# Asking for an expert's weight piece only when the piece ahead of the last one has landed

**Profile.** The page is one execution under the profiler, slowest core; times in us unless marked ns, Lnnn a source line. Parts: engine busy times, 40 slices in busy tenths (PEclk is TensorE's granted clock), DMA queues, the critical chain, the costliest instruction groups (busy, mean ns, idle before and its releaser), DMA issues. The chain is left out here.

```text
span 2788.7 us, 41920 instructions
## 1 busy us (share of the span) xinstructions
PE 2480.9 (89%) x12467; PEld 2038.4 (73%) x12468; DVE 1785.2 (64%) x2232; ACT 1292.5 (46%) x1558; POOL 741.7 (27%) x668
## 2 busy tenths in 40 slices
PE   7989998999899899996997968699999999999991
PEld 5767877877787787784775857588778777787780
DVE  3346887788778865553654548567667668566745
ACT  3243354345334533332432214267667667666650
POOL 2002222222222212120000222244444445444443
PEclk9999999999999999998998989899999999999995
DMA  3312222321222223225355231689989999989943
GB/s 103 75 42 68 59 46 49 81 61 46 54 69 54 54 69 84 79 58 192 125 163 198 92 102 61 241 278 306 292 263 304 298 295 333 286 280 289 347 95 142
DMA packets 241811, 427.62 MB, mean 153 GB/s; under 512 B 24808, under 2 KB 148712, under 8 KB 241710
## 3 DMA queue, kind: packets, MB, share of 16 engines
q1 hardware_dynamic: 208894, 342.31, 38.9%
q0 software_dynamic: 32816, 83.96, 11.8%
HBM read 366.68 MB, written 93.51 MB: 165 GB/s over the span
## 5 line engine op out<-in xcount | busy, mean ns | idle before, releaser
L59 PE MATMUL dn_pj<-x_hi,dn_hi 128*128 128x512 f32 x1024 | 438.3, 428 | 3.8 <-DVE dn_lo L916 2.1
L61 PE MATMUL dn_pj<-x_hi,dn_lo 128*128 128x512 f32 x1024 | 410.2, 401 | 0.0
L60 PE MATMUL dn_pj<-x_lo,dn_hi 128*128 128x512 f32 x1024 | 409.1, 399 | 0.0
L1000 DVE SCALAR_TENSOR_TENSOR uc_half<-u_in,par,uc_half 128x512 f32<-128x512 f32 x480 | 383.2, 798 | 13.1
L59 PE MATMUL gu_ps<-e_hi,xg_hi 128*128 (+1 forms) x752 | 313.4, 417 | 0.0
L2383 DVE TENSOR_TENSOR e_lo<-e_raw,e_hi (+1 forms) x128 | 292.9, 2289 | 27.6 <-ACT e_hi L2323 27.3
L2224 POOL DMA_INDIRECT y_acc<-y_block,idx_scatter x98 | 190.2, 1941 | 437.2 <-DMA y_acc<-y_block,idx_scatter 313.7
L61 PE MATMUL gu_ps<-e_hi,xg_lo 128*128 (+1 forms) x752 | 297.5, 396 | 0.0
L60 PE MATMUL gu_ps<-e_lo,xg_hi 128*128 (+1 forms) x752 | 296.6, 394 | 0.0
L2323 ACT ACTIVATE e_hi<-e_raw (+1 forms) x128 | 245.2, 1917 | 50.6 <-PEq L84 33.8
L1139 POOL TENSOR_TENSOR a_lvl<-a_t,lvl_mask 128x512 f32<-128x512 f32 x112 | 167.8, 1514 | 349.4 <-PE dn_a L678 221.2
(11 more groups left out here) (366 smaller groups left out, 5129.7 us busy)
## 6 DMA issues: line engine op xcount, KB each, us to landing
e_raw<-in_w_gate_e_dram SPq DMA_DIRECT2D x128, 512.0 KB, 5.5
e_raw<-in_w_up_e_dram SPq DMA_DIRECT2D x128, 512.0 KB, 7.2
e_raw<-in_w_down_e_dram SPq DMA_DIRECT2D x128, 512.0 KB, 8.1
dn_raw<-in_w_in_dram SPq DMA_DIRECT2D x64, 512.0 KB, 8.8
gate_rows<-qkv_next SPq DMA_DIRECT2D x16, 512.0 KB, 2.8
br_raw<-in_w_oa_dram SPq DMA_DIRECT2D x16, 512.0 KB, 4.1
br_gate<-gate_rows SPq DMA_DIRECT2D x32, 256.0 KB, 4.4
br_raw<-in_w_ob_dram SPq DMA_DIRECT2D x16, 512.0 KB, 4.2
```

The source lines that it names most:

```text
L59: nc.tensor.matmul(out, w_hi, x_hi, start=first, stop=False)
L60: nc.tensor.matmul(out, w_hi, x_lo, start=False, stop=False)
L61: return nc.tensor.matmul(out, w_lo, x_hi, start=False, stop=last)
L1000: ins = stt(out=uc[:], in0=u_in[:, t:t + HALF], scalar=w, in1=uc[:], op0=ALU.mult, op1=ALU.add)
```

**Timings so far.**

| | us |
|---|---|
| median of 3 runs | 2793.47 (2782.72 to 2798.86) |
| the profiled execution's own time | 2790.27 |
| its span | 2788.7 |
| TensorE matmuls busy | 2480.9 (89% of the span) |
| VectorE, ScalarE, GpSimd busy | 1785.2, 1292.5, 741.7 |
| median from issue to landing of 512 KB: gate, up, down | 5.5, 7.2, 8.1 |

**Reference program.**

```python
def routed_experts(xf, eidx, wts, w_gate, w_up, w_down):   # D_MODEL 1024, EXPERT_FF 256
    ...                                                    # assignments sorted by expert, blocks of 128 rows
    xb = x_pad[row_tok].reshape(n_blocks, EXPERT_BLOCK, d)

    def expert_block(args):
        xblk, e = args
        hid = jax.nn.silu(xblk @ w_gate[e]) * (xblk @ w_up[e])
        return hid @ w_down[e]

    yb = lax.map(expert_block, (xb, block_e)).reshape(n_rows, d)
    y = jax.ops.segment_sum(yb * row_w[:, None], row_tok, num_segments=t + 1)
    return y[:t]
```

**Modification.** Ahead of each piece SyncE now also waits until the piece that was requested last but one has landed: piece 1 of expert e-1 for piece 0 of expert e, the down piece of expert e-3 for piece 1 of expert e, and piece 0 of expert e+2 for the down piece of expert e. At most two pieces are then outstanding when a third would have been requested.

```diff
+                def last_but_one(e, i):
+
+                    sem, count = ((w_in[1], e * 32), (w_in[GU], (e - 2) * 32), (w_in[0], (e + 3) * 32))[i]
+                    known = isinstance(e, int)
+                    if not known or (i == 0 and e > 0) or (i == 1 and e > 2) or (i == GU and e + 2 < E):
+                        sp.wait_ge(sem, count)
+                        alone(sp, self.passed)
+
@@ load_gate_up
                     for i in range(GU):
                         arrived(e, i)
+                        last_but_one(e, i)
                         if not isinstance(e, int) or e >= 2:
                             sp.wait_ge(lo_s, e * GU + (i + 1 - 2 * GU))
@@ load_down
                     arrived(e, GU)
+                    last_but_one(e, GU)
                     if not isinstance(e, int) or e >= 2:
                         sp.wait_ge(dlo_s, e - 1)
```

**Forecast.** The prediction took TensorE to bound the experts' stage, with a cost near 0 for the weight queue. From 2793.5 us it took 4 us for earlier gathered rows, giving about 2789 us, range 2768 to 2816.

**After the run.** The kernel needs nearly the same time, 0.35% more.

| | us |
|---|---|
| median before, 20 runs | 2791.92 (2782.72 to 2799.98) |
| median after, 20 runs | 2802.30 (2785.23 to 2814.36) |
| ratio after to before | 1.0035, 95% interval 1.0022 to 1.0048 |
| the profiled execution's own time, after | 2804.23 |
| its span | 2802.6 |

What follows compares the result with a forecast made beforehand.

Steps and rivals of the forecast that it cites:

- TensorE sets the pace and weights have slack: Experts' stage, 1800 to 2700 us: TensorE busy 97.1 of 100 us; ScalarE waits only 13.3 us for gate and up pieces.
- TensorE's one wait for data: Experts' stage: the only TensorE wait the profile names as for data is for gathered token rows, 24.0 us in 12 waits.
- the overlap: Weight queue in the experts' stage: 1.7 us of request time fits under a second piece's 3.1 us in flight; cost near 0.
- The 1.7 us: Estimated time before a new request's data flow: fastest 512 KB landing, 3.3 us, of which 1.6 us would be transfer.
- gathered rows gain at most 8 us, counted as 4: Experts' stage: gathers and scatters find fewer weight packets ahead; a third of 24.0 us goes, 8 us, half counted.
- The 4 us were a half: Gain at gathered rows: 8 us halved to 4 because the two queues may be served in turn whatever their depth.
- The way to the other side: Some DMA engines run dry between pieces; 64 experts lose 0.6 us each, about 2830 us; slower by over 0.5%: chance 0.27.

**Why the prediction was wrong.**

The prediction was a gain of about 4 us within the scatter; the change cost 10.4 us by the medians (2791.92 to 2802.30, ratio 1.0035, interval 1.0022 to 1.0048). The main cause: with at most two weight pieces outstanding, the DMA engines fall idle in the two stretches where experts with a single block of rows follow each other (at about 2300 to 2390 and 2590 to 2660 us) and weights are the limit. Between 2300 and 2390 us all traffic fell from 336 to 305 GB/s, the engines' idle share rose from 0.5% to 5.1%, and over the stage TensorE's waits behind late weights rose from 8.4 to 23.5 us. With the rule applied only to the requests of these stretches (those of 23 of the 64 experts) the kernel took 2806.44 us against 2792.86; with the rule everywhere else, 2788.38. The two differences, +13.6 and -4.5 us, add up to +9.1; each is uncertain by about 6 us, so this agrees with the +10.4 of the whole change.

Point by point:

- That TensorE sets the pace and weights have slack was right for most of the stage and wrong for the two stretches. The prediction had the row of one of them before it (TensorE busy 90.92 us of 100, DMA engines 1.00 busy) and treated it as a footnote. It also said that TensorE's one wait for data was for gathered rows; the trace before held 8.4 us more, mostly behind late weights, under the name of the hidden block. All of the loss lies in the stretches.
- The step that failed is the overlap: a new request needs 1.7 us before its data flow, the second piece stays in flight for 3.1 us meanwhile, so the weight queue does not run dry and the cost is near 0. The rule's cost in the stretches, put at nothing, is 13.6 us. The 1.7 us itself was about right: in a kernel that asks for a piece only when the last one has landed, 1.8 us passed from a landing to the first data of the next piece (median of 162 pieces, counted from the packets of its trace). And the queue as a whole hardly ran dry. Over 24 requests in the first stretch no weight packet was in flight 3.4% of the time, against 2.0% before, and in the second 6.3% against 6.9%, while the idle share of the engines rose by 4 and by 5 points. So, as far as the packets tell, single engines had run out while others still worked on the piece in flight; the trace does not say which engine a packet used. SyncE's timeline after shows what it did to the pace (start us, duration, instruction; the first request of a piece in each line):

```profile
2306.72 0.91 SPq L2194 DMA_DIRECT2D e_raw<-in_w_down_e_dram  x2
2310.20 0.34 SPq L2183 DMA_DIRECT2D e_raw<-in_w_gate_e_dram  x1
...
2316.40 0.34 SPq L2183 DMA_DIRECT2D e_raw<-in_w_gate_e_dram  x1
...
2318.97 1.27 SPq L2194 DMA_DIRECT2D e_raw<-in_w_down_e_dram  x2
2326.13 0.35 SPq L2183 DMA_DIRECT2D e_raw<-in_w_gate_e_dram  x1
...
2328.71 0.34 SPq L2183 DMA_DIRECT2D e_raw<-in_w_gate_e_dram  x1
...
2382.97 1.40 SPq L2194 DMA_DIRECT2D e_raw<-in_w_down_e_dram  x2
```

  and before, where the same six experts begin and end:

```profile
2303.17 0.90 SPq L2184 DMA_DIRECT2D e_raw<-in_w_down_e_dram  x2
...
2375.21 0.90 SPq L2184 DMA_DIRECT2D e_raw<-in_w_down_e_dram  x2
```

  Each request after waits for the landing of the one before the last. From 2306.72 to 2316.40 are 9.7 us, and in these SyncE also has to notice the landing and issue. Over the 18 pieces of six experts such a turn took 8.5 us on average (6.0 to 10.1). Two pieces per turn are a piece per 4.2 us: 76.3 us for the six experts, against 72.0 us before, one piece per 4.0 us. At a turn of 8.5 us the pace of before needs about 2.1 pieces outstanding, by my estimate; two are just too few. The requests also bunch: at 2316.40 and 2318.97, then none until 2326.13.
- The Trainium skill bears on the 1.7 us: its page "DMA: Bandwidth & Descriptors", section "Anatomy of one DMA — SWDGE (gpsimd) path", gives a fixed part of about 2.0 us per DMA plus bytes over 436 GB/s, fitted for transfers issued by GpSimd. For 512 KB that makes 3.2 us, an estimate; the trace agrees for the fastest landing before (3.3 us) and not for the median (7.1 us), and these transfers were issued by SyncE.
- That gathered rows gain at most 8 us, counted as 4, was right in direction. TensorE's waits for rows fell from 24.0 to 13.3 us with the change; with the rule everywhere but in the two stretches the kernel was 4.5 us faster (1 to 13 by the interval). That this is so near the 4 us is luck, for the 4 was half of a third of the waits, two shares taken by guess. How the rows come earlier was not isolated.
- The 4 us were a half because the two queues might be served in turn whatever their depth. The share of the engines' time that rows took stayed at 27.1% against 27.4% when the weights fell back, so what the weights gave up was left empty in that stretch; in which order an engine serves the queues, no run here shows. The Trainium skill's page "DMA: Bandwidth & Descriptors", section "Queues, rings and completion order", says that an engine takes turns between the queues it has work for.
- The way to the other side, that some engines run dry and each of the 64 experts loses 0.6 us, 2830 us in all, named the mechanism that happened. 13.6 us over the 23 experts of the two stretches are 0.59 us each; but the 0.6 was a third of the 1.7 us with no row for the third, so this agreement is luck too. Wrong was that all 64 would pay.
- No term of the sum was the clock of TensorE. Between the two profiled executions, 13.9 us apart, TensorE's busy time for the same instructions grew by 7.5 us, and the three matmuls of the down product, which run just behind a wait for late weights, by 9.5 us; the granted clock fell to its lower level nine times between 1800 and 2700 us instead of six.

The result does not show that the shortage is cured at two and a half pieces. When a piece was asked for as soon as half of the piece before the last had landed, the kernel took 2803.71 us (ratio 1.0029, interval 1.0011 to 1.0047); its waits for weights were gone, its waits for rows had grown to 38.0 us, and the engines were still idle 5.0% of the time between 2300 and 2390 us. What leaves them idle there stays open.

**What to carry to other kernels.**

A limit on outstanding transfers is priced in the stretch where the transfers are the limit, not in the average of the stage. Divide the time from request to landing, as it is there with all other traffic, by the spacing at which pieces are needed: this says about how many must be outstanding. The kernel before had both numbers. Its 512 KB transfers landed in the stretch of 2300 to 2390 us after

```profile
DMA to landing us min/median/max: 5.6/9.2/12.6
```

and a piece was requested every 4.0 us, which makes 2.3 by the median; the prediction had taken the fastest landing of the whole stage, 3.3 us. The quotient is a warning and not a rule: a transfer also waits for those ahead of it, so with fewer outstanding it lands sooner, and two and a half pieces, which should have done by it, did not. When a rule helps in one part of a stage and hurts in another, apply it to each part alone; the two times show whether the account is complete.

**What the runs showed of the hardware.**

- Between 2300 and 2390 us the DMA engines were 99.5% taken with up to three pieces of 1 MB outstanding (336 GB/s) and 94.9% with two (305 GB/s), beside the traffic of rows. With one they were 66.6% taken (201 GB/s); over the same 24 requests of weights, 0.66 (200 GB/s) against 0.99 (330 GB/s) with three.
- With two outstanding, 8.5 us passed on average there from the request of a 1 MB piece to the request that waits for its landing, 6.0 at the least. The 3.1 us that 1.05 MB take at the 333 GB/s of the full stretch before are no measure of this.
- Where TensorE stalls more, its granted clock is lower, which adds to the price: it was 0.95 between 2300 and 2400 us and 0.93 between 2600 and 2700 us after, where both were 0.98 before, a mean over its two levels of 1.2 and 2.4 GHz. At the end of each of the five longest waits behind late weights, or within 0.9 us of it, the clock fell to the lower level. Behind the wait of 2.98 us that ended at 2372.48:

```profile
2372.70:2376.10 3.40, 3.40 (x9) 2.61 (x9) 3.16 (x4) 0.88 (x2) 0.00 (x0) 0.50 0.94 336
```

  The three matmuls of the down product, which come first behind such a wait, rose from 444.6 to 454.1 us of busy time in all. The first of them, from a mean of 395 to 405 ns, by the row of the profile after:

```profile
L59 PE MATMUL y_ps<-ed_hi,hid_hi 128*128 128x512 f32 x376 | 152.4, 405 | 26.1 <-DVE hid_lo L2406 25.4
```
